# Two projected feature chunks move from the start phase into differential attention, and the filling steps are laid over all 32 units

## The edit

`FIRST_OF["diff"]` goes from 7 to 5: chunks 5 and 6 (queries and keys of heads 2 and 3) are projected in diff, which now has 20 halves, and the start phase has chunks 0 to 4. Two halves stay ahead of the units; the other 18 are 144 steps, laid 4 or 5 to a unit over all 32 units. A unit in which one half ends and the next begins does the end before its transposes and the beginning after its values.
The stacks of head 0 were loaded, split and subtracted in the start phase, on ACT, DVE and POOL, under chunk 6. Now the last twelve transfers of the start phase load them (six behind the landing of chunk 4), and diff splits and subtracts them, on ACT and DVE, before its first scores. So the first scores come after one and a half projected halves, where they came before both. `compress` goes ahead of chunk 4 (it was ahead of chunk 5), `second_layer` between the halves of chunk 4 (it was ahead of chunk 6), and the loads for `compress` come one chunk earlier.

```diff
-FIRST_OF = {"start": 0, "diff": 7, "swa": 15, "cmp": 18}
+FIRST_OF = {"start": 0, "diff": 5, "swa": 15, "cmp": 18}
...
-    WITH_HIDDEN, WITH_SECOND = LAST - 2, LAST - 1
+    WITH_HIDDEN = LAST - 1
...
             for c in range(LAST):
                 load_chunk(c + 2)
-                if c == WITH_HIDDEN:
-                    sp.wait_ge(hidden, 2)
-                    for h in range(2):
-                        sp.wait_ge(f_out[h], 16 * WITH_HIDDEN)
-                    for j in range(4):
-                        src = feat_dram[(QA, KA)[j % 2][0], A_QK * (j // 2):A_QK * (j // 2 + 1), :]
-                        for band in range(3):
-                            sp.dma_start(a_raw[A_QK * band:A_QK * (band + 1), j, :], src).then_inc(a_raw_in, 16)
                 store(c)
-                if c == VC + 1:
+                if c == VC:
                     for h in range(2):
                         sp.wait_ge(f_out[h], 16 * (VC + 1))
                     for kv in range(2):
...
                             group = (KV + 1) * kv + g
                             sp.dma_start(cc[0:HD, group, :], src).then_inc(cc_in, 16)
                             sp.dma_start(cc[HD:P, group, 0:S - 1], src[:, 1:S]).then_inc(cc_in, 16)
+            sp.wait_ge(hidden, 2)
+            for kind, (chunk, _) in enumerate((QA, KA)):
+                for h in range(2):
+                    sp.wait_ge(f_out[h], 16 * (chunk + 1))
+                for m in range(2):
+                    for band in range(3):
+                        sp.dma_start(a_raw[A_QK * band:A_QK * (band + 1), 2 * kind + m, :],
+                                     feat_dram[chunk, A_QK * m:A_QK * (m + 1), :]).then_inc(a_raw_in[kind], 16)
...
-            def a_stack(j):
-                act.wait_ge(a_raw_in, 16 * 12)
-                nc.scalar.activation((qs, ks)[j % 2][:, j // 2, :], a_raw[:, j, :], ACT.Copy,
-                                     scale=A_QK ** -0.5 / slope4(0) if j % 2 == 0 else 1.0).then_inc(a_high, 1)
-
             for c in range(LAST):
-                if c == WITH_SECOND:
-                    for j in range(4):
-                        a_stack(j)
                 split_chunk(c + 1)
                 if c == WITH_HIDDEN:
...
-                if c == WITH_SECOND:
+                evacuate(c)
+                if c == WITH_HIDDEN:
                     act.wait_ge(second_done, 1)
                     act.wait_ge(zeroed, 4)
                     nc.scalar.copy(kch[:, :, 0:NCMP], kp[:, 0:NC2].rearrange("p (g n) -> p g n", g=KV)).then_inc(key_high, 1)
...
                         for part_of in range(2):
                             part = slice(HD * part_of, HD * part_of + NCMP)
                             nc.scalar.copy(vc3[part, g, 0, :], vp[g][part, 0:HD]).then_inc(key_high, 1)
-                evacuate(c)
...
                     lam_products()
-                if c == WITH_SECOND:
-                    for j in range(0, 4, 2):
-                        dve.wait_ge(a_high, j + 1)
-                        q_low = qs[A_QK:2 * A_QK, j // 2, :]
-                        nc.vector.scalar_tensor_tensor(out=q_low, in0=a_raw[A_QK:2 * A_QK, j, :],
-                                                       scalar=A_QK ** -0.5 / slope4(0), in1=q_low.bitcast(F32),
-                                                       op0=ALU.mult, op1=ALU.subtract)
                 split_chunk(c + 1)
                 if c == WITH_HIDDEN:
...
-            for j in range(1, 4, 2):
-                pool.wait_ge(a_high, j + 1)
-                k_low = ks[2 * A_QK:K, j // 2, :]
-                nc.gpsimd.tensor_tensor(k_low, a_raw[2 * A_QK:K, j, :], k_low.bitcast(F32), ALU.subtract)
 
...
                 a, b = ring.hi[:, c % 2, :, :], ring.lo[:, c % 2, :, :]
                 for h, copied in ((0, left), (1, right)):
+                    if c == WITH_HIDDEN and h == 1:
+                        second_layer()
                     if c == 0:
...
                 if c == WITH_HIDDEN:
                     compress()
-                if c == WITH_SECOND:
-                    second_layer()
                 features(c)
...
+        FIRST_RAW = [0, 2, 1, 3]
+
         def raw_of(j):
-            return raw[:, j % 2, :]
-
-        def half_at(n):
-
-            u = LEAD + n // 2
-            return (u, range(4 * (n % 2), 4 * (n % 2) + 4)) if u < fill.halves else None
-
-        def split_at(n):
-            return (n + 7) // 4 if n % 4 == 1 and n < UN - 4 else None
+            return raw[:, j % 2, :] if j >= LOADS else first_raw[:, FIRST_RAW[j], :]
+
+        def step_of(n):
+            return STEPS * n // UN
+
+        def steps_at(n):
+
+            parts = []
+            for t in range(step_of(n), step_of(n + 1)):
+                u = LEAD + t // KT
+                if not parts or parts[-1][0] != u:
+                    parts.append((u, []))
+                parts[-1][1].append(t % KT)
+            return parts
+
+        def ended_at(n):
+            return [u for u, ks in steps_at(n) if ks[-1] == KT - 1]
+
+        def crosses(n):
+            return len(steps_at(n)) > 1
+
+        SPLIT_AT = {}
+        for j in range(2, fill.halves // 2 + 1):
+            SPLIT_AT[next(n for n in range(1, UN) if step_of(n) >= 2 * KT * (j - 2))] = j
 
         def scale_of(u):
...
                 h, m, kind = j // LOADS, j % LOADS // 2, j % 2
                 if j >= LOADS + 2:
-                    sp.wait_ge((q_ready, k_ready)[kind], j // 2 - LOADS // 2)
+                    sp.wait_ge((q_ready, k_ready)[kind], j // 2)
+                if h >= A_H // 2:
+                    for i in range(2):
+                        sp.wait_ge(sig.stored[i], fill.stores + 16 * (kind + 1))
                 part = HD * (h % 2) + A_QK * m
...
         @block.scalar
         def _(act):
             def stack(j):
                 h, m, kind = j // LOADS, j % LOADS // 2, j % 2
-                act.wait_ge(raw_in[j % 2], 48 * (j // 2 - 1))
+                if h == 0:
+                    act.wait_ge(a_raw_in[kind], 96)
+                else:
+                    act.wait_ge(raw_in[j % 2], 48 * (j // 2 - 1))
                 if h >= 2:
                     act.wait_ge(scored, 2 * NT * (h - 1))
...
                                ov[:, :].rearrange("p (q d) -> p q d", q=NT)).then_inc(copied, 1)
 
             fill.split_high(act, 1)
+            for j in (0, 2):
+                stack(j)
             fill.copy_out(act, 0, scale_of(0))
+            for j in (1, 3):
+                stack(j)
+            fill.copy_out(act, 1, scale_of(1))
...
-            fill.copy_out(act, 1, scale_of(1))
             for n in range(UN):
                 h, pos = n // NT, n % NT
                 if n + 1 < UN:
                     exponential(n + 1, 0)
+                if crosses(n):
+                    for u in ended_at(n):
+                        fill.copy_out(act, u, scale_of(u))
                 high_part(n)
-                if half_at(n) and n % 2 == 1:
-                    fill.copy_out(act, half_at(n)[0], scale_of(half_at(n)[0]))
+                if not crosses(n):
+                    for u in ended_at(n):
+                        fill.copy_out(act, u, scale_of(u))
                 if n + 1 < UN:
                     exponential(n + 1, 1)
                 if pos == 0 and h >= 1:
                     write_out(h - 1)
-                if split_at(n):
-                    fill.split_high(act, split_at(n))
+                if n in SPLIT_AT:
+                    fill.split_high(act, SPLIT_AT[n])
                 if 1 <= pos <= LOADS and h + 1 < A_H:
                     stack(LOADS * (h + 1) + pos - 1)
...
             def stack(j):
                 h, m = j // LOADS, j % LOADS // 2
-                dve.wait_ge(stack_high, j + 1 - LOADS)
+                dve.wait_ge(stack_high, (FIRST_RAW[j] if j < LOADS else j) + 1)
                 low = qs[A_QK:2 * A_QK, 2 * (h % 2) + m, :]
                 nc.vector.scalar_tensor_tensor(out=low, in0=raw_of(j)[A_QK:2 * A_QK, :], scalar=A_QK ** -0.5 / slope4(h),
...
 
             fill.split_low_on_vector(dve, 1)
+            for j in (0, 2):
+                stack(j)
+            for j in (1, 3):
+                stack_keys(j)
             for m in range(2):
                 add_bias(0, m)
...
+                if n - 1 in SPLIT_AT:
+                    fill.split_low_on_vector(dve, SPLIT_AT[n - 1])
 
         @block.tensor
         def _(pe):
...
                     values_run(nc, ov[:, HD * qt:HD * (qt + 1)], pth[:, g % GS], ptl[:, g % GS], run,
                                lambda kt: va[:, kt, h, :, :], r == 0, r == len(runs[n]) - 1).then_inc(valued, 1)
 
+            fill.project(pe, 0, range(KT))
+            fill.project(pe, 1, range(0, 4))
             for m in range(2):
                 scores(0, m)
-            fill.project(pe, 0, range(KT))
-            fill.project(pe, 1, range(KT))
+            fill.project(pe, 1, range(4, KT))
...
                 scores(1, m)
             for n in range(UN):
```

(47 more changed lines are left out.)

## The computation

```python
h = rmsnorm(x, norm_w) @ w_in                       # x: 1 x 1024 x 1024, float32
(qa, ka, va, ga, qb, kb, vb, gb, qc, kc, vc, ks, vs, kw, vw, gl, gc) = jnp.split(h, offsets, axis=-1)
qa = qa.reshape(b, s, A_HEADS, 2, A_QK)             # 4 heads x 2 maps x 32
ka = ka.reshape(b, s, A_HEADS, 2, A_QK)
...
sc = jnp.einsum('bqhd,bkhd->bhqk', qb, kk) * scale + bias
p = jax.nn.softmax(jnp.where(valid, sc, NEG), axis=-1)
a = probs(q1b, k1) - lam * probs(q2b, k2)
out = jnp.einsum('bhqk,bkhd->bqhd', a, v)
...
x = x + jnp.concatenate([ya, yb, yc], axis=-1) @ w_out
```

## The kernel as it stood

| | before |
|---|---|
| time, median of 3 runs | 823.45 us (822.16 to 826.91) |
| span of the profiled execution | 821.5 us |
| PE busy | 744.2 us (91%) |
| DVE busy | 557.8 us (68%) |
| ACT busy | 433.8 us (53%) |
| POOL busy | 200.2 us (24%) |
| projection matmuls of the start phase (L764 to L766) | 336, of 394, 389 and 389 ns mean |
| projection matmuls of diff (L180 to L182, `a_projected`) | 384, of 400, 396 and 395 ns mean |

### One profiled run, no edit

The page is one execution under the profiler, slowest core; times in us unless marked ns, Lnnn a source line. Parts: engine busy times, 40 slices in busy tenths (PEclk is TensorE's granted clock), DMA queues, the critical chain, the costliest instruction groups (busy, mean ns, idle before and its releaser), DMA issues. The chain is left out here.

```text
span 821.5 us, 15638 instructions
## 1 busy us (share of the span) xinstructions
PE 744.2 (91%) x5980; PEld 639.3 (78%) x5980; DVE 557.8 (68%) x1266; ACT 433.8 (53%) x993; POOL 200.2 (24%) x123
## 2 busy tenths in 40 slices
PE   4699999999898989777989999898999999699996
PEld 4599877677676767666868878797999999688885
DVE  4876222164999888838755998799999999823332
ACT  5745121033666666536743422597999999722121
POOL 3663000020000000002106431535258543212220
PEclk9899999999999999869998999899999999989998
DMA  8510646143233321153135431500002111224431
GB/s 315 205 58 1 206 130 179 57 110 103 82 99 91 90 90 52 53 122 118 51 93 144 113 94 40 143 2 2 2 3 66 44 49 53 70 71 144 154 102 52
DMA packets 32939, 75.04 MB, mean 91 GB/s; under 512 B 5344, under 2 KB 13920, under 8 KB 32224
## 3 DMA queue, kind: packets, MB, share of 16 engines
q1 hardware_dynamic: 32864, 74.03, 29.4%
HBM read 57.76 MB, written 16.25 MB: 90 GB/s over the span
## 5 line engine op out<-in xcount | busy, mean ns | idle before, releaser
L1712 ACT ACTIVATE n_probs<-n_probs,n_negated_max 128x640 f32<-128x640 f32 (+7 forms) x128 | 94.9, 741 | 19.8 <-DVE n_negated_max L1772 18.9
L1781 DVE SCALAR_TENSOR_TENSOR n_probsT_low<-n_turned,n_probsT_high 128x512 f16<-128x512 f32 (+3 forms) x192 | 94.3, 519 | 14.4 <-ACT n_probsT_high L1722 12.2
L818 PE MATMUL n_turned<-identity,n_probs 128*128 128x128 f32 x528 | 80.8, 277 | 3.9 <-ACT n_probs L1712 3.1
L1722 ACT ACTIVATE n_probsT_high<-n_turned 128x512 f16<-128x512 f32 (+3 forms) x192 | 81.1, 458 | 2.9 <-PE n_turned L818 2.2
L1916 PE MATMUL n_scores<-w_and_keys_high,stacks 128*128 128x256 f32 (+2 forms) x192 | 74.8, 390 | 3.7 <-PEq L1338 1.8
L164 POOL TENSOR_TENSOR w_and_keys_low<-w_raw,w_and_keys_high 128x1024 fp32r<-128x1024 f32 x7 | 17.2, 2451 | 221.3 <-ACT w_and_keys_high L149 221.0
L818 PEld LDWEIGHTS n_turned<-identity,n_probs 128*128 128x128 f32 x528 | 60.8, 141 | 12.7 <-ACT n_probs L1712 9.5
L1917 PE MATMUL n_scores<-w_and_keys_low,stacks 128*128 128x256 f32 (+2 forms) x192 | 61.9, 333 | 0.0
L2111 PE MATMUL o_acc<-stacks,o_yT_high 128*128 128x512 f32 x128 | 51.8, 405 | 3.4 <-POOL o_yT_low L2084 3.4
L937 ACT ACTIVATE a_probsT_high<-a_turned 128x512 f16<-128x512 f32 (+3 forms) x48 | 21.8, 489 | 61.6 <-PE a_turned L818 61.6
L180 PE MATMUL a_projected<-xT_high,w_and_keys_high 128*128 128x512 f32 x128 | 51.2, 400 | 0.7 <-ACT staged L189 0.7
(11 more groups left out here) (280 smaller groups left out, 2217.8 us busy)
## 6 DMA issues: line engine op xcount, KB each, us to landing
w_raw<-in_w_feat SPq DMA_DIRECT2D x23, 512.0 KB, 4.1
features<-staged SPq DMA_DIRECT2D x30, 256.0 KB, 2.7
a_raw<-features SPq DMA_DIRECT2D x36, 128.0 KB, 2.6
s_raw<-features SPq DMA_DIRECT2D x18, 256.0 KB, 4.0
branches_b_c<-in_x SPq DMA_DIRECT2D x8, 512.0 KB, 3.8
silu_gates<-staged SPq DMA_DIRECT2D x16, 256.0 KB, 2.0
gatesT<-silu_gates SPq DMA_DIRECT2D x8, 512.0 KB, 5.0
keys_and_w_out_raw<-in_w_out SPq DMA_DIRECT2D x4, 1024.0 KB, 5.0
```

What stands on the lines that cost most here:

```text
L818: mm = nc.tensor.transpose(dst[:, j, :], src[:, c:c + P], ident[:, :])
L1712: nc.scalar.activation(pr[:, n % PS, 0:w], pr[:, n % PS, 0:w], ACT.Exp, scale=-1.0, bias=nmax[:, hb % 4, qt:qt + 1], accum_out=sums[:, hb ...
L1722: nc.scalar.activation(pth[:, g % GS, 0:k, :], tp[g % TS][:, 0:k, :], ACT.Copy, scale=PSCALE).then_inc(t_high, 1)
L1781: nc.vector.scalar_tensor_tensor(out=ptl[:, g % GS, 0:k, :], in0=tp[g % TS][:, 0:k, :], scalar=PSCALE, in1=pth[:, g % GS, 0:k, :], op0=ALU ...
```

## A guess before measuring

TensorE was taken to bound the start phase, PE and DVE alternately the units of diff. Terms -21.8 + 5 + 1 + 2.5 + 4.7 + 1.5 + 1 - 2.7 gave -8.8 us: 815 us, likely 808.5 to 821.5.

## Timing with the edit

Change in run time: +1.2%.

The changed kernel takes 835.15 us (median of 4 runs, 833.69 to 835.61), the kernel before took 824.94 us beside it (822.16 to 826.91). The ratio is 1.0121, with a 95% interval of 1.01 to 1.0143: slower by 1.2%, where 815 us was forecast.

The account below looks back on a forecast made before the run.

Parts of the forecast that it names:

- the late first scores: Head of diff: keys' stack ends after PE's projected halves, less projection covers the first softmax; +3.5 us.
- The 21.8 us off the start phase: Start phase: two chunks of 16 steps at 0.68 us removed, all on the path; -21.8 us.
- The boundary: Start phase to diff: twelve loads now follow the last matmul and must issue before engines cross; about +5 us idle PE.
- the keys: Head of diff: the keys' stack ends about 1 us after PE's one and a half halves; +1 us.
- the shorter cover: Head of diff: the first scores have less projection over their softmax; +2.5 us.
- The units: Units 0 to 27 of diff: added steps half lost, +4.7 us, and two more weight splits on DVE, +1.5 us.
- 4.7 for steps: Units 0 to 27: half a step more each, 9.5 us in all, half taken as lost; +4.7 us.
- 1.5 for splits: Units of diff: two more weight splits on DVE; +1.5 us.
- The last four units and the end: End of diff: 18 steps, 12.2 us, go where PE idles 8.7 of 24 us; about +1 us.
- The clock's return in swa: Clock should stay at 2.4 GHz and swa not begin at 1.2 GHz; -2.7 us, an estimate.
- The way to slower: Units PE-limited, all 9.5 us and splits paid, boundary idle drops clock to 1.2 GHz: about 827 us; slower's chance 0.07.

Follow-up runs that it names:

- the run with fewer steps: Changed kernel with 18 of the 144 projection steps inside the units left out, half borders kept; 829.59 us, ratio 1.0041 to the kernel before.

## Looking back

### Why the prediction was wrong

**The main cause.** The kernel got slower because the head of differential attention (from its first matmul to unit 1) became exposed: the stacks of head 0 could be loaded only behind the last chunk of a now shorter start phase, so the phase boundary and the first scores came late. In the trace the boundary cost 5.6 us more (7.49 instead of 1.91) and the head 10.4 us more (30.17 instead of 19.79), 16 us together, of a net loss of 12.1. With the stacks loaded and filled in the start phase again (from older chunks, without their four subtractions), the first scores ahead of both projected halves and everything else left as changed, the kernel took 822.41 us, ratio 0.9969 to before, instead of 835.15 and 1.0121. With the chunks left in the start phase and all else changed, the head among it, it was as slow as with them moved: 838.27 us, ratio 1.0155.

**The step that failed** is the price of the late first scores: 3.5 us in the sum, 10.4 measured. It is the largest miss and not the only one. The forecast was 8.8 us less and the span grew by 12.1, a miss of 20.9 us: 6.9 at the first scores, 5.8 in swa, 3.3 in the last units, 2.8 in units 1 to 28, 2.4 in the start phase, 0.6 at the boundary, less 0.9 in the phases behind. Every term erred to the same side, and the chance given to a slower kernel was 0.07.

**The 21.8 us off the start phase: right for the matmuls, 2.4 too much for the phase.** TensorE's busy time in it fell by 22.0 us, as two chunks of 16 steps of 0.68 us make. The start phase up to its last matmul shrank by 19.4 us (183.20 to 163.79), as the matmuls of the compressed branch also waited 3.9 instead of 1.9 us for their loads, which come one chunk earlier now, and the chunk matmuls began 1.0 us later in that execution (84.1 instead of 83.1 us). These two make 3.0 us; the 0.6 us by which that is too much have no name.

**The boundary, +5 forecast: right, +5.6 measured.** All engines entered the next block together, and the twelve loads took 5.47 us to issue. With only these loads moved ahead of the last store (and taken from older chunks), the boundary was back at 1.93 us, and the kernel took 829.46 us.

**The late first scores, +3.5 forecast (1 for the keys, 2.5 for the shorter cover): the term that was most mis-sized, 10.4 measured.** Before, both projected halves, 10.9 us of matmuls, ran after the first scores and hid the softmax of the first units. After, half of one half did, 2.7 us. The scores of unit 2 then waited 5.6 us for VectorE, where they had waited 0.6. And the idle stretches of 7.1 us at the boundary and of 5.6 us here were each followed by matmuls at 1.2 GHz: the same 84 matmuls took 23.49 instead of 18.54 us. With only the loads moved early they took 21.01, so about 2.5 us of low clock belong to the boundary and 2.5 to the wait in the head, each from the difference of two executions. The forecast had the clock's price only in its way to slower, not in the sum. On the spacing of matmuls at 1.2 GHz the Trainium skill ("TensorE: Matmul & The Clock Gate", section "Wait — 56ns, not 53.3ns?") gives 426.7 ns from start to start for 512 columns; the step of three at 1.28 us agrees. For the full clock the same section gives 215.7 ns, and here it was 227 (0.68 us by three): the measurement decides.

**The units, +6.2 forecast (4.7 for steps, 1.5 for splits): too low, 9.0 measured, and for another reason.** That half of the added steps is free was roughly right: with 15 steps less in these units, at an unchanged layout, 4.2 of 10.2 us came back. What was missed is the even layout, 4 or 5 steps to each unit. Halves now end and begin inside units, behind weight splits that are made just in time; TensorE waited 4.4 us for these and 2.6 us for the bank of the half before, waits that did not exist. With four steps in every unit and halves that end at unit borders (two more halves were projected ahead for it), the units took 137.8 us for 907 matmuls, and with the even layout 141.4 for 905; before the change 136.6 for 905. So 4.2 of the 9.0 us are the steps, and of the other 4.8 the old borders give 3.6 back.

**The last four units and the end, +1 forecast: +4.3 measured.** That steps are nearly free in these units was right for steps laid evenly between the transposes: with four steps in each of the four units the stretch took 16.59 us, with 3.5 steps a unit (chunks not moved) 16.10, and before the change, without any, 16.18. In the changed kernel, with 18 steps, it took 20.50, and taking out two of them at unchanged places did not help (20.70, part of it at a lower clock). The borders of the halves put 7, 1 and 8 steps between one unit's transposes and the next's. So TensorE waited 1.8 us before those of unit 30, and those of unit 31 came 3.2 us late: its mixed rows were ready at 362.24 us and were turned at 365.41. How the 4.3 us divide between the places of the steps and the two more of them is not shown exactly; most of it is the places. (The forecast read its idle time and clock from 338 to 362 us, which takes in the first 4.4 us of swa; the units without filling, with the end, run from 341.47 to 357.65 with 8.1 us idle.)

**The clock's return in swa, -2.7 forecast: wrong in sign, +3.1 measured.** The clock did stay at 2.4 GHz up to swa (1.00, where it was 0.54), and swa's first matmuls ran at full speed. But swa begins with loads and stacks, on whose chain the matmuls wait. Finishing the first matmuls sooner only made the wait longer. Waits of TensorE in swa, before and after:

```profile
PE b_scores L1299 <- DVE b_negated_max L1241: 4.3, 4, 2.2
```

```profile
PE b_scores L1318 <- DVE b_negated_max L1260: 8.4, 4, 6.2
```

swa's first load was issued at 368.92 us, 1.4 us after the phase began (before the change at once, 357.67 after 357.65), as swa's loads wait for the last store of diff to land, and that store now lies at the very end (issued at 366.59 us). That accounts for 1.4 of the 3.1 us. And behind the wait of 6.2 us the clock fell to half again: two neighbouring matmuls at 386.03 and 386.45 us are 0.42 us apart. With the old head put back swa was as long (69.15 us against 65.73), so this loss is not the head's.

**The way to slower that the forecast named** (every step paid, and the clock dropping behind the boundary, 827 us) had the fall of the clock right and the steps wrong, and it too lacked the bare softmax of the first units. Its 827 us lie 8 us under the measured time.

### What to carry to other kernels

Work that fills idle time in one phase also covers the latency of what the next one needs. Before moving it, follow the chain across the boundary: last result, store, load, preparation, first use, and the first turn of the pipeline behind it, and count how much independent work remains after the first link, not only before it. An idle engine in a phase is worth only as much as the steps can be put where its chain does not wait, on borders where their operands are ready: 16 steps in four nearly idle units cost 0.4 us when they stood four before each transpose, and over 4 us in heaps of 7 and 8. A faster stretch in front of a chain of loads was worth nothing here.

### What the runs showed of the hardware

One saving was not foreseen. Two subtractions of 32 x 1024 on VectorE, for the stacks of head 0, took 5.56 us in the kernel before, while GpSimd ran two like them; in the changed kernel, with GpSimd idle, they took 2.35 us. No run put GpSimd back beside them, so that it is the cause is likely and not shown. First before, then after:

```profile
171.47 5.72 POOL L716 TENSOR_TENSOR stacks<-branches_b_c,stacks 32x1024 fp32r<-32x1024 f32 x2 [87.89 <-ACT stacks L508]
172.71 5.56 DVE L679 SCALAR_TENSOR_TENSOR stacks<-branches_b_c,stacks 32x1024 fp32r<-32x1024 f32 x2
```

```profile
173.59 2.35 DVE L985 SCALAR_TENSOR_TENSOR stacks<-branches_b_c,stacks 32x1024 fp32r<-32x1024 f32 x2
```

In the trace of the kernel before nothing waits for the pair, so this gained nothing. The granted clock fell to 1.2 GHz behind each longer wait of TensorE in the changed kernel that was looked at (7.1, 5.6 and 6.2 us), and in other runs behind waits of 3.3, 3.0 and once 1.8 us; behind the wait of 2.2 us in swa before the change it stayed at 2.4 GHz. Where it could be separated, at the boundary and in the head, the price of a wait was its length and about 2.5 us of slower matmuls. This price scatters: behind the same wait of 7.1 us the slow matmuls went on for 5.7 us in the changed kernel and for 4.4 in the run with fewer steps.
